# A shorter GELU chain on VectorE with the top-k piece in its gap, and more row sums on VectorE

## The chip, the core and the metric

The kernel runs on one core of a Trainium2 chip. The metric is the device time of one execution in microseconds (us), as the median of several runs. The engines named below are TensorE (PE, matrix products), VectorE (DVE), ScalarE (ACT), GpSimd (POOL, which here issues the gathers) and SyncE (SP, which here issues the loads of weights).

## What is computed

The layer has a mixer (a gated short convolution and a stick-breaking attention with 8 heads) and then a PEER block: each of the 512 tokens picks, for each of 8 heads, 16 experts out of 16384 by two top-16 searches over 128 keys each and one over the 256 sums of the two. That makes 128 experts per token. The part around the change is, cut to what matters:

```python
def expert_block(args):                      # 128 tokens at a time
    hb, ib, gb = args                        # hidden rows, 128 expert numbers, 128 gates per token
    u = u_tab[ib]                            # one row of 1024 per token and expert
    act = jax.nn.gelu(jnp.einsum('td,ted->te', hb, u))
    return jnp.einsum('te,ted->td', gb * act, v_tab[ib])
```

`jax.nn.gelu` is the tanh form, which equals a / (1 + exp(-B (a + A a^3))) with A = 0.044715 and B = 1.5958.

## The kernel before

The tokens are worked on in four tiles (j = 0 to 3) of 128. The 128 experts of a tile are 32 batches (b) of four. For each expert POOL gathers 128 rows of 8 KB, one per token: the u row and the v row side by side. The rows go into a ring of 10 slots, which grows by 4 wider places in tile 2. A gather waits until the row that last held its slot has been used up.

For each batch DVE takes four dot products of the gathered u rows with the hidden rows (L967), multiplies them with the gates (L973) and makes the argument of the exponential (L974 to L976). ACT takes the exponential (g_exp, in `batch`, L739), DVE adds one, takes the reciprocal and multiplies (L978 to L980); the result are the four coefficients `coef`. The v rows, scaled by the coefficients and summed, can then go two ways. On PE, ACT first copies the identity matrix scaled by a coefficient into `diag`, and PE multiplies it with the row into the PSUM tile `py` (L1280). On DVE, one operation multiplies the row and adds it to an accumulator (L991), which is added to `py` at batch 23 (`fold`). The list `BY_DVE` says how many of a batch's four rows go to DVE: the last ones of the batch. Before the change these are 39 rows of tile 0, 36 of tile 1 and none of tiles 2 and 3.

Each engine has its own program, and all programs are written out in one common order by `step(j, b, ...)`. A step calls parts that an engine has ahead of its batch (`before`), the batch, and the parts behind it (`after`). In tile 0 up to batch 24 and in tile 1 up to batch 24 other work is woven into the steps: up to batch 15 of tile 0 the input projections of the next 384 tokens (PE at L1067 and L1060; ACT evicts them; DVE convolves them at L811 to L818) and, from batch 6, the attention heads of the second tile; in batches 16 to 24 the gates, the branches and the output product; from batch 25 of tile 0 to batch 8 of tile 1 the 16 attention heads of tiles 2 and 3; from batch 9 of tile 1 their gates and outputs. An attention head is a chain over engines: logits on PE (L1080), Abs, Exp and Ln on ACT (the tile `sp`), additions and masking on DVE (L834, L836), two sums on PE (L1092, L1097), Exp on ACT, a mask on DVE (L852), values on PE (L1111). PE's order within a step is values, logits, projection, the rows of the batch, and then the sums of the head.

The top-k search of a head (the same 8 heads per tile) is cut into four pieces: `find_first` (begins at L899), `find_second` (L912), `choose` (L925) and `pick` (L938). One piece is done in each step, one head ahead of the batches that use it. Before the change the piece stands behind the whole batch on DVE, DVE's own row sums included. Once per four steps PE makes a query product for the next search (L1244) and its scores (L1255).

A helper `link` makes the next instruction of an engine wait for the one before it, where it reads its result. Each engine works strictly in order, so an instruction that waits holds everything behind it on that engine.

Of the kernel before, what the change touches and what calls it, by code (L numbers as in the profile page):

```python
# [22 lines left out]
ALU = mybir.AluOpType  # L23
ACT = mybir.ActivationFunctionType
# [6 lines left out]
TILES = SEQ // P  # L31
# [10 lines left out]
GELU_A = 0.044715  # L42
GELU_B = 1.5957691216057308
# [7 lines left out]
NBATCH = SEL // BATCH  # L51
# [3 lines left out]
SCRATCH = 4096  # L55

PRIME_AT, FOLD_AT, NORM_AT = 16, 23, 24
BY_DVE = [2 if b < 16 else 1 if b < FOLD_AT else 0 for b in range(NBATCH)]
BY_DVE += [0 if b < 1 else 1 if b < 9 else 2 if b < FOLD_AT else 0 for b in range(NBATCH)]
BY_DVE += [0] * (2 * NBATCH)  # L60
PAIR_AT = NORM_AT + 1

# [20 lines left out]
class Chain:  # L83
# [5 lines left out]
    def link(self, ins):  # L89
        self.k += 1  # L90
        ins.then_inc(self.sem, 1)
        self.eng.wait_ge(self.sem, self.base + self.k)


def hybrid_block(nc, xT, x, g1, cw, g2, gf, sk, weights, table, out):
    with ExitStack() as ctx:
        def sb(name, shape, dt=F32):
            return ctx.enter_context(nc.sbuf_tensor(name, shape, dt))

        def sem(name):  # L100
            return ctx.enter_context(nc.semaphore(name))
# [62 lines left out]
        g_arg = sb("g_arg", [P, 2, BATCH])  # L164
        g_exp = sb("g_exp", [P, 2, BATCH])
# [57 lines left out]
        arg_ready = sem("arg_ready")  # L223
        gexp_ready = sem("gexp_ready")
        coef_ready = sem("coef_ready")
# [28 lines left out]
        def by_dve(n):  # L254

            return BY_DVE[n]

        def by_dve_before(n):

            return sum(BY_DVE[:n])  # L260

        def by_pe_before(n):

            return BATCH * n - by_dve_before(n)

        def row_of(r):

            slot = PLACES[r][0]
            return rows[:, slot, :] if slot < RING else front[:, 2 * D * (slot - RING):2 * D * (slot - RING + 1)]
# [11 lines left out]
        def acc_of(j):  # L281

            return h2[:, (j + 1) % 2, :]

        def h2_of(j):

            return h2_last if j == TILES - 1 else h2[:, j % 2, :]

        def staging(j):

            return (x1[:, 0, :], h2[:, 1, :], h2[:, 0, :], x1[:, 1, :])[j]
# [71 lines left out]
        def step(j, b, batch, before, after):  # L363

            if b < 2:
                piece = (j, 1, 2 + b)
            elif b < 26:
                piece = (j, 2 + (b - 2) // 4, (b - 2) % 4)
            else:
                piece = (j + 1, (b - 26) // 4, (b - 26) % 4)  # L370
# [4 lines left out]
            def one_batch():  # L375
                if b == 0:
                    before.get("tile", nothing)(j)
                batch(j, b, b % 2)
                if piece[0] < TILES:
                    after.get("topk", nothing)(*piece)  # L380

            if asks:
                before.get("query", nothing)(*asked)
# [3 lines left out]
            if j == 0 and b < PAIR_AT:  # L387
# [12 lines left out]
                if 6 <= b < PRIME_AT:  # L400
                    attention(b - 6, units, 1, before, after, one_batch)
                else:
                    before.get("proj", nothing)(1, units)
                    one_batch()
                    after.get("proj", nothing)(1, units)
# [7 lines left out]
            elif j < 2:  # L413
# [6 lines left out]
                if j == 1:  # L420
# [8 lines left out]
                    if b in PAIR_OUTS:  # L429
                        before.get("pair out", nothing)(PAIR_OUTS[b])  # L430
                one_batch()
                after.get("values", nothing)(*stages[2])
                after.get("sums", nothing)(*stages[1])
# [126 lines left out]
        def _(eng):  # L560
            chain = Chain(eng, act_self)
            link = chain.link

            def activation(*a, **k):
                return nc.scalar.activation(*a, **k)  # L565
# [170 lines left out]
                    eng.wait_ge(nm_ready, HEADS * f + h + 1)  # L736
                    activation(esc[:], score[:], ACT.Exp, bias=nmax[:], accum_out=esum[:, 0:1]).then_inc(es_ready, 1)

            def batch(j, b, u):  # L739

                n = NBATCH * j + b
                eng.wait_ge(arg_ready, n + 1)
                activation(g_exp[:, u, :], g_arg[:, u, :], ACT.Exp, scale=-GELU_B).then_inc(gexp_ready, 1)
                eng.wait_ge(coef_ready, n + 1)
                if n >= 2:
                    eng.wait_ge(v_done, by_pe_before(n - 1))
                for s in range(BATCH - by_dve(n)):
                    activation(diag[:, BATCH * u + s, :], ident[:], ACT.Copy,
                               scale=coef[:, u, s:s + 1]).then_inc(diag_ready, 1)
# [15 lines left out]
            def last(j):  # L765
# [6 lines left out]
            eng.wait_ge(s_masks, 1)  # L772
            root_first = {"norm": lambda f: root(0) if f == 0 else None}
            program(batch,
                    before={"head": square, **root_first},
                    after={"head": head_scale, "proj": proj, "logits": attn, "weights": weights_of,
                           "values": attended, "gate units": gates, "root": root, "norm": norm, "query": query,
                           "residual": load_pair, "pair gates": pair_gates, "pair out": pair_out,
                           "pair root": pair_root, "pair norm": pair_norm, "scores": scores,
                           "softmax": softmax, "root of": root_of, "tile": store, "end": last})  # L780
# [4 lines left out]
        def _(eng):  # L785
            chain = Chain(eng, dve_self)
            link = chain.link
            dve = nc.vector
# [165 lines left out]
            def topk(f, h, p):  # L954
                (find_first, find_second, choose, pick)[p](f, h)

            def batch(j, b, u):

                n = NBATCH * j + b
                for s in range(BATCH):  # L960
                    if j > 0 and b == 0 and s == 2:
                        eng.wait_ge(v_done, by_pe_before(n))
                        dve.tensor_copy(staging(j - 1), py[:]).then_inc(py_copied, 1)
                    slot, lap, _ = PLACES[BATCH * n + s]
                    row = row_of(BATCH * n + s)
                    eng.wait_ge(row_in[slot], 16 * (lap + 1))
                    ins = dve.tensor_tensor_reduce(out=row[:, 0:D], in0=row[:, 0:D], in1=h2_of(j),  # L967
                                                   scale=1.0, scalar=0.0, op0=ALU.mult, op1=ALU.add,
                                                   accum_out=act[:, u, s:s + 1])
                link(ins)  # L970
                a, arg, co = act[:, u, :], g_arg[:, u, :], coef[:, u, :]

                dve.tensor_tensor(co, a, gate[:, j % 2, BATCH * b:BATCH * (b + 1)], ALU.mult)  # L973
                link(dve.tensor_tensor(arg, a, a, ALU.mult))  # L974
                link(dve.tensor_scalar(arg, arg, GELU_A, 1.0, ALU.mult, ALU.add))
                dve.tensor_tensor(arg, arg, a, ALU.mult).then_inc(arg_ready, 1)  # L976
                eng.wait_ge(gexp_ready, n + 1)
                link(dve.tensor_scalar(a, g_exp[:, u, :], 1.0, None, ALU.add))  # L978
                link(dve.reciprocal(a, a))
                dve.tensor_tensor(co, co, a, ALU.mult).then_inc(coef_ready, 1)  # L980
                for i in range(by_dve(n)):
                    s, k = BATCH - by_dve(n) + i, by_dve_before(n) + i
                    acc = acc_of(j)
                    row = row_of(BATCH * n + s)[:, D:2 * D]
                    if i == 0:
                        eng.wait_ge(coef_ready, n + 1)
                    if k == by_dve_before(NBATCH * j):
                        dve.tensor_scalar(acc, row, coef[:, u, s:s + 1], None, ALU.mult).then_inc(acc_done, 1)
                    else:
                        eng.wait_ge(acc_done, k)  # L990
                        dve.scalar_tensor_tensor(out=acc, in0=row, scalar=coef[:, u, s:s + 1], in1=acc,  # L991
                                                 op0=ALU.mult, op1=ALU.add).then_inc(acc_done, 1)
# [7 lines left out]
            def last(j):  # L1000
# [16 lines left out]
                    after={"head": head, "proj": proj, "logits": attn, "sums": sums, "weights": weights_of,  # L1017
                           "gates": gates, "topk": topk, "tile": scale_out, "end": last,
                           "pair branches": pair_branches})
# [3 lines left out]
        def _(eng):  # L1023
# [246 lines left out]
                    mm(py[:, 512 * half:512 * half + 512], ident[:], x1[:, j % 2, 512 * half:512 * half + 512],  # L1270
                       start=True, stop=False, skip_group_check=True)

            def batch(j, b, u):

                n = NBATCH * j + b
                for s in range(BATCH - by_dve(n)):
                    eng.wait_ge(diag_ready, by_pe_before(n) + s + 1)
                    row = row_of(BATCH * n + s)
                    for half in range(2):
                        ins = mm(py[:, 512 * half:512 * half + 512], diag[:, BATCH * u + s, :],  # L1280
                                 row[:, D + 512 * half:D + 512 * half + 512],
                                 start=False, stop=False, skip_group_check=True)
                    ins.then_inc(v_done, 1)
# [9 lines left out]
                    after={"logits": attn})  # L1293
# [50 lines left out]
```

## Time and profile before

| | |
|---|---|
| median of 3 runs | 1709.63 us (1707.36 to 1712.68) |
| profiled execution | 1710.55 us, span 1708.8 us |
| PE busy (matmul) | 1516.0 us, 89% of the span |
| DVE busy | 1197.8 us, 70% |
| ACT busy | 344.1 us, 20% |
| POOL busy | 635.7 us, 37% |
| read from HBM | 643.90 MB, 378 GB/s over the span |
| of this by the gathers' queue | 536.90 MB |

All times in views count from the start of the span. Busy shares are means over the whole span, and the stages of this kernel have different limits; a time is therefore looked for in the stage to which it belongs. A view of waits names what an instruction waited for, the chain of waits follows back from the last instruction to what released it, step by step. The granted clock of PE is given as a share of its full 2.4 GHz.

### The profile page before, as it was taken

To read this page: it belongs to the slowest core of one execution; us is meant where nothing else is said; L and a number is where in the kernel's file an instruction comes from. 1 tells how busy PE (TensorE), PEld (TensorE's weight loads), DVE (VectorE), ACT (ScalarE), POOL (GpSimd) and SP (SyncE) were. 2 spreads that over 40 slices of the span, in tenths; PEclk is the share of its full clock that TensorE was granted. 3 is DMA by queue.
4 is the path that set the end of the run, shared out by engine and by line. 5 is a ranking of instruction groups with operands and counts; after the bars stand their busy time and mean duration, and the time that the engine had idled before them with its cause. 6 is when DMAs were issued, how large, how long until landed. Compare 5 with 4: busy or idle time off the path is not lost.

```text
span 1708.8 us, 17676 instructions
## 1 busy us (share of the span) xinstructions
PE 1516.0 (89%) x5988; PEld 928.7 (54%) x5988; DVE 1197.8 (70%) x3408; ACT 344.1 (20%) x988; POOL 635.7 (37%) x520
## 2 busy tenths in 40 slices
PE   8898898999998999999989998989997777777777
PEld 7887465655754566667767554545453333333233
DVE  0302776877665777888788776877778777777774
ACT  1312111221111334332211211111121111111111
POOL 0000333333333333443433344545555445445440
PEclk9999999999999999999999999999999999999998
DMA  8456999878999999999999999999999999999994
GB/s 300 170 197 259 386 415 368 343 289 332 412 421 420 421 372 356 399 377 363 421 421 420 414 410 421 421 421 420 421 422 422 421 417 420 422 419 412 417 411 178
DMA packets 91594, 647.16 MB, mean 379 GB/s; under 512 B 10224, under 2 KB 12272, under 8 KB 13552
## 3 DMA queue, kind: packets, MB, share of 16 engines
q0 software_dynamic: 73728, 536.90, 76.8%
q1 hardware_dynamic: 15584, 103.37, 15.7%
q10 hardware_dynamic: 2192, 5.77, 0.9%
q8 instruction: 47, 0.77, 0.2%
q14 instruction: 43, 0.35, 0.1%
HBM read 643.90 MB, written 2.10 MB: 378 GB/s over the span
## 4 chain that ended last, share of the span: by engine, by line
PE 57%; DMA 26%; DVE 9%; POOL 3%; issue 2%; ACT 2%; POOLq 0%; DVEq 0%; ACTq 0%
DMA rows<-table,idx 23%; PE py L1280 22%; PE pf L1067 8%; PE px L1244 4%; DVE rows L967 3%; DMA front<-table,idx 3%; PE pf L1135 3%; PE pf L1185 3%; POOL rows L547 3%; PE pf L1060 2%; PE pf L1097 2%; PE pf L1080 2%; PE px L1215 2%; PE px L1111 2%; PE pf L1146 1%
## 5 line engine op out<-in xcount | busy, mean ns | idle before, releaser
L547 POOL DMA_INDIRECT rows<-table,idx x440 | 543.4, 1235 | 952.0 <-PE py L1280 644.2
L1280 PE MATMUL py<-rows,diag 128*128 128x512 f32 x1460 | 696.5, 630 | 131.0 <-ACT diag L565 130.8
L1280 PEld LDWEIGHTS py<-rows,diag 128*128 128x128 f32 x1460 | 286.4, 201 | 500.2 <-issue 325.3
L967 DVE CUSTOM_DVE_ANT_0 rows<-rows,h 128x1024 f32<-128x1024 f32 x348 | 411.0, 1222 | 85.3 <-DMA rows<-table,idx 84.3
L565 ACT ACTIVATE g_exp<-g_arg 128x4 f32<-128x4 f32 x128 | 26.2, 205 | 885.3 <-DVE g_arg L976 885.3
L1280 PE MATMUL py<-front,diag 128*128 128x512 f32 x288 | 136.2, 623 | 27.7 <-ACT diag L565 27.7
L565 ACT ACTIVATE diag<-ident,coef 128x128 f32<-128x128 f32 x437 | 141.7, 391 | 82.8 <-DVE coef L980 82.2
L1067 PE MATMUL pf<-front,wring 128*128 128x144 f32 (+1 forms) x640 | 146.9, 388 | 2.5 <-DVE front L796 2.5
L967 DVE CUSTOM_DVE_ANT_0 rows<-rows,front 128x1024 f32<-128x1024 f32 x92 | 110.2, 1223 | 40.6 <-DMA rows<-table,idx 40.3
L1067 PEld LDWEIGHTS pf<-front,wring 128*128 128x128 f32 x640 | 99.9, 190 | 44.6 <-issue 3.5
L547 POOL DMA_INDIRECT front<-table,idx x72 | 91.2, 1267 | 85.8 <-PE py L1280 51.1
L1280 PEld LDWEIGHTS py<-front,diag 128*128 128x128 f32 x288 | 55.6, 198 | 103.6 <-issue 64.3
L991 DVE SCALAR_TENSOR_TENSOR h<-rows,coef,h 128x1024 f32<-128x1024 f32 x73 | 93.8, 1285 | 2.6
L1244 PEld LDWEIGHTS px<-h2T,wring 128*128 128x128 f32 x640 | 74.0, 192 | 4.5 <-issue 3.8
L1244 PE MATMUL px<-h2T,wring 128*128 128x128 f32 x640 | 74.7, 275 | 0.0
L565 ACT ACTIVATE front<-pf 128x256 f32<-128x256 f32 (+4 forms) x51 | 26.9, 532 | 198.6 <-PE pf L1067 91.3
L834 DVE SCALAR_TENSOR_TENSOR sp<-pf,sp 128x256 f32<-128x256 f32 (+3 forms) x32 | 19.9, 622 | 63.6 <-ACT sp L565 63.6
L1135 PEld LDWEIGHTS pf<-front,wring 128*128 128x128 f32 x512 | 60.0, 197 | 2.7 <-issue 2.7
L1135 PE MATMUL pf<-front,wring 128*128 128x128 f32 x512 | 60.3, 280 | 0.0
L565 ACT ACTIVATE sp<-sp 128x128 f32<-128x128 f32 (+5 forms) x114 | 57.4, 504 | 2.6
L1185 PE MATMUL pf<-front,wring 128*128 128x256 f32 x256 | 56.6, 380 | 0.0
L565 ACT ACTIVATE sp<-pf 128x512 f32<-128x512 f32 (+3 forms) x72 | 35.6, 495 | 102.1 <-PE pf L1135 58.9
(162 smaller groups left out, 1501.7 us busy)
## 6 DMA issues: line engine op xcount, KB each, us to landing
wring<-weights SPq DMA_DIRECT2D x96, 1024.0 KB, 8.9
rows<-table,idx POOLq DMA_INDIRECT x440, 16.2
x<-x ACTq DMA_DIRECT2D x4, 512.0 KB, 7.6
front<-xT ACTq DMA_DIRECT2D x1, 1536.0 KB, 7.4
front<-table,idx POOLq DMA_INDIRECT x72, 20.9
sk_sb<-sk SPq DMA_DIRECT2D x1, 1024.0 KB, 19.2
out<-x ACTq DMA_DIRECT2D x2, 512.0 KB, 5.6
out<-h ACTq DMA_DIRECT2D x2, 512.0 KB, 7.8
```

The costliest lines, as they stand in the source:

```text
L547: nc.gpsimd.indirect_dma_start(out=row_of(SEL * j + at), out_offset=None, in_=table, in_offset=bass.IndirectOffsetOnAxis(ap=idx[:, j % 2, ...
L565: return nc.scalar.activation(*a, **k)
L967: ins = dve.tensor_tensor_reduce(out=row[:, 0:D], in0=row[:, 0:D], in1=h2_of(j), scale=1.0, scalar=0.0, op0=ALU.mult, op1=ALU.add, accum_o ...
L991: dve.scalar_tensor_tensor(out=acc, in0=row, scalar=coef[:, u, s:s + 1], in1=acc, op0=ALU.mult, op1=ALU.add).then_inc(acc_done, 1)
L1060: ins = mm(two_banks(u)[:, t // 2, 256 * (t % 2):256 * (t % 2) + 256], hT[:, c, P * t:P * t + P], w[:, c, :], start=(c == 0), stop=(c == D ...
L1067: ins = mm(two_banks(u)[:, half, 0:n], w[:, c, half * P:(half + 1) * P], hT[:, c, lo(g):lo(g) + n], start=(c == 0), stop=(c == DC - 1))
L1080: ins = mm(logit_banks(f, h)[:, m * P:(m + 1) * P], kT[r, h // 2, m * P:(m + 1) * P], qT[r, h // 2, col(f):col(f) + P], start=(m % 4 == 0) ...
L1097: ins = mm(logit_banks(f, h)[:, 0:m * P].rearrange("p (m n) -> p m n", n=P), neg_ones[:], src, start=False, stop=True, skip_group_check=True)
L1135: ins = mm(pf[:, 0, (2 * k + half) * P:(2 * k + half + 1) * P], w[:, c, half * P:(half + 1) * P], h_tile(f)[:, c, :], start=(c == 0), stop ...
L1185: ins = mm(pf[:, d % 2, 256 * half:256 * half + 256], w[:, c, half * P:(half + 1) * P], hT[:, c, P:3 * P], start=(c == 0), stop=(c == DC - 1))
L1244: ins = mm(query_bank(f, h)[:, t * P:(t + 1) * P], w[:, c, t * P:(t + 1) * P], h2T[:, c, :], start=(c == 0), stop=(c == DC - 1))
L1280: ins = mm(py[:, 512 * half:512 * half + 512], diag[:, BATCH * u + s, :], row[:, D + 512 * half:D + 512 * half + 512], start=False, stop=F ...
```

## The change

Three things are changed. The argument of the exponential is made by two fused operations on DVE instead of three, and ACT makes the whole factor 1 / (1 + exp(..)) by Exp, Ln and Exp; DVE then needs a single multiplication. The top-k piece of the step is moved into the batch, between the making of the argument and the wait for ACT's result. `BY_DVE` gives DVE 58 rows of tile 0 (three in batches 4 to 15, two in the others up to 22) and 44 of tile 1 (two in batches 1 to 22). The three `batch` functions take the piece as a fourth argument; PE's is otherwise unchanged.

```diff
-BY_DVE = [2 if b < 16 else 1 if b < FOLD_AT else 0 for b in range(NBATCH)]
-BY_DVE += [0 if b < 1 else 1 if b < 9 else 2 if b < FOLD_AT else 0 for b in range(NBATCH)]
+BY_DVE = [3 if 4 <= b < 16 else 2 if b < FOLD_AT else 0 for b in range(NBATCH)]
+BY_DVE += [2 if 1 <= b < FOLD_AT else 0 for b in range(NBATCH)]
 BY_DVE += [0] * (2 * NBATCH)
...
-                batch(j, b, b % 2)
-                if piece[0] < TILES:
-                    after.get("topk", nothing)(*piece)
+                batch(j, b, b % 2, piece if piece[0] < TILES else None)
...
                 eng.wait_ge(arg_ready, n + 1)
-                activation(g_exp[:, u, :], g_arg[:, u, :], ACT.Exp, scale=-GELU_B).then_inc(gexp_ready, 1)
+                g = g_exp[:, u, :]
+                link(activation(g, g_arg[:, u, :], ACT.Exp, scale=-GELU_B))
+                link(activation(g, g, ACT.Ln, bias=1.0))
+                activation(g, g, ACT.Exp, scale=-1.0).then_inc(gexp_ready, 1)
                 eng.wait_ge(coef_ready, n + 1)
...
                 dve.tensor_tensor(co, a, gate[:, j % 2, BATCH * b:BATCH * (b + 1)], ALU.mult)
-                link(dve.tensor_tensor(arg, a, a, ALU.mult))
-                link(dve.tensor_scalar(arg, arg, GELU_A, 1.0, ALU.mult, ALU.add))
-                dve.tensor_tensor(arg, arg, a, ALU.mult).then_inc(arg_ready, 1)
+                link(dve.scalar_tensor_tensor(out=arg, in0=a, scalar=GELU_A, in1=a, op0=ALU.mult, op1=ALU.mult))
+                dve.scalar_tensor_tensor(out=arg, in0=arg, scalar=1.0, in1=a, op0=ALU.add,
+                                         op1=ALU.mult).then_inc(arg_ready, 1)
+                if piece is not None:
+                    topk(*piece)
                 eng.wait_ge(gexp_ready, n + 1)
-                link(dve.tensor_scalar(a, g_exp[:, u, :], 1.0, None, ALU.add))
-                link(dve.reciprocal(a, a))
-                dve.tensor_tensor(co, co, a, ALU.mult).then_inc(coef_ready, 1)
+                dve.tensor_tensor(co, co, g_exp[:, u, :], ALU.mult).then_inc(coef_ready, 1)
```

## Rows read from the trace of the kernel before

**Rows 1.** Four stages: stretch, its length, busy us (instructions) by engine, clock, DMA.
```profile
254.00:433.00 179.00, 165.91 (x638) 101.89 (x637) 135.34 (x352) 36.30 (x100) 62.39 (x48) 0.94 0.86 333
433.00:600.00 167.00, 154.74 (x747) 101.39 (x746) 112.59 (x319) 34.99 (x94) 58.66 (x49) 0.96 1.01 421
600.00:760.00 160.00, 160.00 (x742) 102.31 (x741) 131.34 (x370) 58.60 (x150) 68.52 (x52) 1.00 0.97 374
860.00:1690.00 830.00, 696.16 (x2109) 357.69 (x2108) 631.99 (x1861) 142.29 (x468) 382.00 (x310) 0.95 1.00 415
```

**Rows 2.** Chain of waits, 640 to 760 us: start, us, engine, output, line.
```profile
680.38 5.35 PE py L1280 x12
...
691.55 5.35 PE py L1280 x12
...
711.34 3.57 PE px L1244 x32
```

**Rows 3.** Chain of waits, 270 to 440 us.
```profile
271.78 3.43 PE py L1280 x8
...
276.52 10.53 PE pf L1067 x32
...
369.67 1.22 DVE rows L967
...
374.38 0.16 DVE coef L973
...
376.35 6.33 PE py L1280 x8
```

**Rows 4.** Instructions in order, 688 to 696 us: start, us, engine, line, operation, idle.
```profile
688.66 0.16 DVE L973 TENSOR_TENSOR coef<-act,gate 128x4 f32<-128x4 f32 x1
...
688.93 0.17 DVE L975 TENSOR_SCALAR g_arg<-g_arg 128x4 f32<-128x4 f32 x1
...
690.18 0.99 ACT L565 ACTIVATE diag<-ident,coef 128x128 f32<-128x128 f32 x3 [0.64 <-DVE coef L980]
...
691.58 0.70 ACT L565 ACTIVATE sp<-pf 128x640 f32<-128x640 f32 x1 [0.26 <-PE pf L1080]
...
695.13 1.22 DVE L967 CUSTOM_DVE_ANT_0 rows<-rows,h 128x1024 f32<-128x1024 f32 x1
```

**Rows 5.** Instructions in order, 339 to 394 us: first of a piece, next behind it.
```profile
342.35 0.29 DVE L899 MAX8 tops<-px 128x8 f32<-128x128 f32 x1
...
344.01 0.28 DVE L845 TENSOR_SCALAR sp<-pf 128x128 f32<-128x128 f32 x1
...
378.42 0.42 DVE L925 MAX8 score<-cand 128x8 f32<-128x256 f32 x1
...
380.98 0.29 DVE L845 TENSOR_SCALAR sp<-pf 128x128 f32<-128x128 f32 x1
...
390.93 0.17 DVE L938 TENSOR_SCALAR cab<-ci 128x16 uint32<-128x16 uint32 x1
...
393.88 0.28 DVE L845 TENSOR_SCALAR sp<-pf 128x128 f32<-128x128 f32 x1
```

**Rows 6.** Instructions in order, 186 to 200 us: batch 0 of tile 0.
```profile
190.88 0.16 DVE L973 TENSOR_TENSOR coef<-act,gate 128x4 f32<-128x4 f32 x1
...
192.86 5.92 PE L1280 MATMUL py<-rows,diag 128*128 128x512 f32 x8 [6.02 <-ACT diag L565]
```

**Rows 7.** DVE's groups by line and shape: count, busy us, mean ns, idle before.
```profile
L991 DVE SCALAR_TENSOR_TENSOR h<-rows,coef,h 128x1024 f32<-128x1024 f32 x73 | 93.8, 1285 | 2.6
```

**Rows 8.** Two stretches of 7 us, columns as in Rows 1.
```profile
290.00:297.00 7.00, 2.66 (x18) 1.89 (x16) 6.49 (x17) 0.49 (x2) 4.61 (x3) 0.95 1.01 412
297.00:304.00 7.00, 6.83 (x12) 3.04 (x12) 6.76 (x17) 2.41 (x7) 0.93 (x1) 0.56 0.80 297
```

**Rows 9.** Gathers from 1450 to 1600 and 300 to 450 us: count, median us to landing.
```profile
rows<-table,idx POOLq DMA_INDIRECT x42, 21.8
...
rows<-table,idx POOLq DMA_INDIRECT x40, 7.8
```

More of the change, by code:

```diff
@@ L737, in softmax, with batch @@
                     activation(esc[:], score[:], ACT.Exp, bias=nmax[:], accum_out=esum[:, 0:1]).then_inc(es_ready, 1)
-            def batch(j, b, u):
+            def batch(j, b, u, piece):
                 n = NBATCH * j + b
                 eng.wait_ge(arg_ready, n + 1)
-                activation(g_exp[:, u, :], g_arg[:, u, :], ACT.Exp, scale=-GELU_B).then_inc(gexp_ready, 1)
+                g = g_exp[:, u, :]
+                link(activation(g, g_arg[:, u, :], ACT.Exp, scale=-GELU_B))
+                link(activation(g, g, ACT.Ln, bias=1.0))
+                activation(g, g, ACT.Exp, scale=-1.0).then_inc(gexp_ready, 1)
                 eng.wait_ge(coef_ready, n + 1)
@@ L955, in topk, with batch @@
                 (find_first, find_second, choose, pick)[p](f, h)
-            def batch(j, b, u):
+            def batch(j, b, u, piece):
                 n = NBATCH * j + b
@@ L1271, in start_tile, with batch @@
                        start=True, stop=False, skip_group_check=True)
-            def batch(j, b, u):
+            def batch(j, b, u, piece):
                 n = NBATCH * j + b
```

## The prediction

> **What bounds the kernel now.** I read the activity in slices and the table of stages first, then the chain of waits stage by stage, then the order of single instructions in two stages. The table of stages [rows 1] says where there is time to win. From 433 to 600 us and from 860 us on the DMA share is 1.00 to 1.01 at 415 to 421 GB/s: what arrives there sets the pace, and an engine that gets faster only waits longer for rows. Short of that rate are 254 to 433 us (333 GB/s) and 600 to 760 us (374 GB/s). Missing there, against 421, are 179 x 88/421 = 37 us and 160 x 47/421 = 18 us of transfer. No more than these 55 us can be won between 254 and 760 us; a gain or loss in these two stages moves the whole DMA-bound rest behind it.
>
> In the second of them TensorE (PE) is busy 160.00 of 160 us, and the chain goes from matmul to matmul: one step lasts 691.55 - 680.38 = 11.17 us, of which the three rows summed on PE are 5.35, or 1.78 each; every fourth step has a query product of 3.57 more [rows 2]. In the first, PE is busy 166 of 179 us, but the chain changes engine: through steps 4 and 5 it is PE alone (one row 3.43/2 = 1.72, a projection 10.53), while in later steps it runs PE, ScalarE (ACT), VectorE (DVE) and back. There the four dot products take 374.38 - 369.67 = 4.71 us and PE waits for the coefficients until 376.35 [rows 3].
>
> **The change part by part.** *Shorter chain on DVE.* Before, from the first small product to the coefficients being ready for ACT and for DVE's own sums took 690.18 - 688.66 = 1.52 us [rows 4]. Afterwards there are three small operations ahead of the piece and one behind it. The fused operation on 128x4 is not in the trace; the spacing of the neighbours is 0.27 for two [rows 4], and with a third of 0.10 I take 0.37 ahead of the piece and 0.20 behind it, 0.57 in all (bounds: 0.3 if all overlap, 0.9 if each costs 0.3). DVE thus saves 0.95 us in each of the 128 batches. ACT's two added operations (at most 0.99/3 = 0.33 each by the neighbouring 128x128 copies [rows 4]) end under the piece, of which the shortest has 344.01 - 342.35 = 1.66 us [rows 5]. Without a piece (tile 3, from batch 26 on) their cost shows, some 0.5 against the 0.95: a gain of 0.2 to 0.4 at the very end; I take 0.2.
>
> *The piece ahead of the coefficients.* The pieces are 1.66 (first search), 2.56 (choose) and 2.95 (pick) [rows 5]; the second search, an estimate, lies near the first at 1.78, which makes a mean of 2.24. The coefficients come P - 0.95 later than now: 0.7, 0.8, 1.6 or 2.0 us. Behind that wait stand, on ACT, the copies that make the diagonals, and after them the Abs, Exp and Ln of the attention head and the eviction of the projection; on PE, the rows and all its later products; on DVE, its own row sums; on the GpSimd queue, the gathers into those slots. SP's queue of weights is not passed.
>
> *Batch 0.* PE stands 6.02 us for the first diagonals [rows 6]. The piece there is choose: 190.88 + 0.57 + 2.56 = 194.0 for the start of the diagonals against 190.88 + 1.52 = 192.4 now, +1.6. The stage behind it is PE's own until about 275 us, so it stays.
>
> *Steps 4 and 5.* PE does one row less each, -2 x 1.72 = -3.4, in full, since PE is alone on the chain there.
>
> *Steps 6 to 15.* Here DVE has 0.95 less and one sum more. A sum is 1.285 [rows 7], so +0.3 per step. In steps 7, 9, 12 and 14 PE reaches its rows early and waits for the diagonals. That wait ends later by P - 0.95, PE then has one row instead of two, but the head's product behind them waits for DVE's end, which is 0.3 later: 4 x 0.3 = +1.2. Steps 10 and 11 both have a projection, PE is the bound between them, -1.7. In 15 PE gains 1.7 again, of which DVE's dot products of 16 get little; I count 0.7. Together -1.2. The bounds are -17 (all ten rows in full) and +3 (ten times 0.3).
>
> *Steps 16 to 22.* Seven more sums on DVE, 12 us less on PE: nothing, as this is the stage at 421 GB/s; what hides it is the DMA. If that cover were gone it would be -12.
>
> *The 16 head steps from 560 to 760 us* (batch 25 of tile 0 to batch 8 of tile 1; only the last eight have a sum added). PE falls to 11.17 - 1.78 = 9.4 in tile 1. But what is late next is a loop of DVE and ACT that the new order closes: dot products 4.71, chain 0.57, piece P, then ACT's diagonals and a small copy, about 1.0 until Abs (two rows; three take 691.58 - 690.18 = 1.40 with the wait for PE in it), then Abs to the next dot products 695.13 - 691.58 = 3.55 [rows 4]. That is 9.83 + P. Now the piece lies beside ACT's part; afterwards in series with it. Over four pieces the loop makes 39.3 + 8.95 = 48.3 us, and PE's four steps now make 4 x 11.17 + 3.57 = 48.25: PE's relief is used up entirely. In tile 0's steps, with four rows on PE and no sum on DVE, the loop is longer by two copies and shorter by the smaller head, so about as long. What does not average is the first batch of tile 1, where choose stands ahead of diagonals for which PE has finished everything else, +1.6, and the query steps, where PE still has 13.0 against the loop's 12.8, +0.2. Together +1.8, between -13 (eight rows at 1.72 in full) and +5 (each long piece's loss of 1.1 to 1.6 us kept, none given back by the short ones).
>
> *TensorE's clock.* PE was busy 2.66 of the 7 us before step 7's rows, and in the next 7 us the granted clock was 0.56, most of it at the lower level of 1.2 GHz [rows 8]. One such stretch costs 7 x 0.44 = 3.1 us of PE's work. I leave their number as it is. The Trainium skill, TensorE: Matmul & The Clock Gate, section "HAM oscillation — how this bites in real kernels", says that a PE which waits for its data again and again is throttled again and again and begins each burst slow; the trace agrees that far. By that rule less work for PE in a loop that PE does not set means more slow stretches, and with two more the sum below would be +5 instead of -1.
>
> *Tiles 2 and 3.* No row moves. Rows stay in their slots P - 0.95 longer, but a gather waits 21.8 us from issue to landing there, against 7.8 where the DMA has room [rows 9], so 14 us of queue cover at most 2. At the two tile boundaries I leave +0.3 (0 to 2).
>
> *Sum.* +1.6 - 3.4 - 1.2 + 0 + 1.8 + 0.3 - 0.2 = -1.1. The profiled execution itself took 1710.55 us (span 1708.8), 0.92 above the median of the runs, 1709.63. So 1709.4 on its own time, and 1708.5 on the median.
>
> **The rivals.** *A, PE's relief shows.* 160.00 of 160 us busy [rows 1] speaks for it, and that each wait named above might overlap more than I think. In full it is 1.72 x 12 = 20.6 in tile 0 up to step 15 and 13.7 in tile 1, against 1.6 lost in batch 0: 1709.6 - 33 = 1677. Against it: the loop of 9.83 + P holds 48.3 us, and in steps 7 to 15 the chain is on DVE. A partial form (steps 6 to 15 win half) ends near 1700. *B, later coefficients cost more than the rows give.* One mechanism: PE and ACT wait for the piece. Place: steps 7, 9, 12, 14 of tile 0 and the 16 head steps. Price: +5 instead of +1.8 in the head steps, and two more slow stretches of 3.1 in tile 0: 1708.5 + 3.2 + 6.2 = 1718. It decides from the point at which PE stands longer for a diagonal than the row it was spared, P - 0.95 over 1.72, which is so for pick only; for it speaks that PE already stands 4.3 of the 7 us before step 7 [rows 8], against it that choose and both searches stay under 1.72. *C, the longer hold starves the DMA* in the last 830 us: some 60 batches x 0.3 us would be 18, 1727; the 14 us of queue speak against it. *D, the change does not do what it says*, the three small operations on ACT being no faster: that alone would move 128 x 0.95 us on DVE, which lies under the DMA in two thirds of them; same time as the forecast.
>
> **How the numbers follow.** Between runs the kernel spread over 5 us, so about 0.3% (5 us) is what can be told from no change. Forecast with D: 0.46, no change, 1708.5, own range 1704 to 1714. A in full or in part: 0.32, faster. B: 0.19, slower. C: 0.03, slower. The range for 8 in 10 leaves out the lower half of A and C with the last of B: 1695 to 1719.
>
> **What would show each step.** Batch 0's first row sum on PE near 194.5 instead of 192.86; PE's start of step 6 about 2 us earlier than now; DVE idle for Ln before the head's addition, ACT's Abs directly behind its diagonals, and PE with gaps between 660 and 760 us, at steps of 11.5 and 12.4 to 12.8 in turn. From 860 us on, 415 to 421 GB/s as now. The forecast is wrong if PE is still gapless there at steps below 10.6, or if the stage from 254 to 433 us shrinks by more than 6 us.

## The result, and the profile after

The changed kernel takes 1717.57 us (median of six runs, 1714.55 to 1720.23), the kernel before beside it 1709.08 (six runs, 1707.36 to 1712.68). The ratio is 1.0048 with a 95% interval of 1.0034 to 1.0063: slower by 8.5 us, where 1708.5 and no change had been forecast. The profiled execution of the changed kernel took 1715.92 us (span 1714.2), that of the kernel before 1710.55 (span 1708.8). The two traces thus differ by 5.4 us; the other 3.1 come from where these two executions lie in their runs, 1.65 under the one median and 1.5 over the other. In the changed kernel's trace batch 0 begins 1.4 us earlier than in the other (189.50 against 190.88), so behind that point 6.8 us are lost.

Four stages of the changed kernel, as in [rows 1]: stretch, its length, busy us (instructions) of PE, PE's weight loads, DVE, ACT and POOL, granted clock, DMA share, GB/s.

```profile
254.00:433.00 179.00, 152.52 (x625) 98.17 (x624) 146.52 (x338) 38.65 (x114) 61.75 (x48) 0.90 0.89 342
433.00:600.00 167.00, 142.21 (x697) 93.90 (x696) 113.54 (x290) 36.66 (x109) 59.29 (x48) 0.94 1.01 420
600.00:760.00 160.00, 148.15 (x692) 94.42 (x691) 130.75 (x331) 60.39 (x165) 67.33 (x50) 0.98 0.94 362
860.00:1690.00 830.00, 709.76 (x2108) 363.57 (x2108) 588.88 (x1622) 170.49 (x622) 356.33 (x310) 0.93 1.00 415
```

PE's busy time falls by 13.4 us in the first stage and by 11.9 in the third. In the first stage the rate rises from 333 to 342 GB/s, worth 179 x 9/421 = 3.8 us. In the third it falls from 374 to 362, which is 160 x 12/421 = 4.6 us lost. The stages at 415 to 421 GB/s are as they were.

What the new order adds is plain in the waits of the changed kernel (waiting instruction, releaser, us in total, times, longest):

```profile
ACT diag L563 <- DVE coef L981: 253.2, 128, 8.0
DVE tops L900 <- PE px L1256: 54.1, 12, 8.0
```

and in the same lines of the kernel before:

```profile
ACT diag L565 <- DVE coef L980: 82.2, 127, 0.7
DVE tops L899 <- PE px L1255: 26.2, 10, 5.0
```

ACT waits 253.2 us instead of 82.2 for the coefficients. The first operation of a search waits 54.1 instead of 26.2 for PE's scores, and now the coefficients stand behind it.

Where the 6.8 us arise is read from the batches' first small products (L973 before, L974 after), each counted from that of batch 0, after minus before. The first two lines share the 1.7 us by which the changed kernel is ahead at batch 7: the +1.6 is read from the diagonals of batch 0. Traces of one and the same order differ in this too, by 1 to 2 us in most stages and by 2.7 in steps 7 to 15, where e9 below takes 135.56 us and e13, the same program up to there, 132.84.

| stretch | forecast | trace |
|---|---|---|
| batch 0 of tile 0 | +1.6 | +1.6 |
| steps 4 and 5 | -3.4 | -3.3 |
| steps 6 to 15 | -1.2 | +0.4 |
| steps 16 to 24 | 0 | -0.5 |
| 16 head steps, tile 0's | (with the next) | +4.4 |
| 16 head steps, tile 1's from batch 1 | +1.8 | +0.9 |
| tiles 1 to 3, up to the last rows | +0.3 | +1.6 |
| last rows on PE | -0.2 | +1.7 |
| sum | -1.1 | +6.8 |

Tile 0's line runs to the second batch of tile 1, with the +1.6 of the first one in it. The lines on steps 6 to 15 and on the last rows lie within what such traces differ by. The two on the head steps do not: seven traces below with the piece behind the batch and the old rows there, and the one of the kernel before, have 95.1 to 95.2 us for tile 1's line and 99.2 to 102.0 for tile 0's, the changed kernel 96.1 and 105.7.

### The profile page after: what moved, and what is told of

Same layout as the page of the kernel before. It is cut to its first block, busy times and chain, and to the rows that moved or that the text cites. A ratio compares the mean times of both kernels' runs of the same rounds, so it can differ in the third digit from the quotient of the medians.

```text
span 1714.2 us, 17337 instructions
## 1 busy us (share of the span) xinstructions
PE 1494.6 (87%) x5880; PEld 916.7 (53%) x5880; DVE 1162.6 (68%) x3051; ACT 383.6 (22%) x1217; POOL 614.9 (36%) x520
## 4 chain that ended last, share of the span: by engine, by line
PE 49%; DMA 26%; DVE 18%; ACT 4%; issue 2%; POOL 1%; DVEq 0%; POOLq 0%; ACTq 0%
PE py L1281 21%; DMA rows<-table,idx 20%; PE pf L1068 8%; DVE rows L968 6%; DMA front<-table,idx 6%; PE px L1245 4%; PE pf L1136 3%; PE pf L1186 2%; PE pf L1061 2%; ACT sp L563 2%; PE pf L1239 2%; ACT diag L563 1%; PE pf L1147 1%; PE pf L1200 1%; DVE h L992 1%
## 5 line engine op out<-in xcount | busy, mean ns | idle before, releaser
L545 POOL DMA_INDIRECT rows<-table,idx x440 | 531.4, 1208 | 957.3 <-PE py L1281 684.2
L1281 PE MATMUL py<-rows,diag 128*128 128x512 f32 x1352 | 663.1, 644 | 155.5 <-ACT diag L563 155.4
L1281 PEld LDWEIGHTS py<-rows,diag 128*128 128x128 f32 x1352 | 270.7, 205 | 505.7 <-issue 306.7
L563 ACT ACTIVATE g_exp<-g_arg 128x4 f32<-128x4 f32 x128 | 26.2, 205 | 770.2 <-DVE g_arg L976 770.0
L563 ACT ACTIVATE diag<-ident,coef 128x128 f32<-128x128 f32 x410 | 133.9, 391 | 253.2 <-DVE coef L981 253.2
L1281 PE MATMUL py<-front,diag 128*128 128x512 f32 x288 | 142.9, 650 | 29.1 <-ACT diag L563 29.1
L992 DVE SCALAR_TENSOR_TENSOR h<-rows,coef,h 128x1024 f32<-128x1024 f32 x100 | 128.5, 1285 | 3.8 <-DVE coef L981 0.3
L545 POOL DMA_INDIRECT front<-table,idx x72 | 82.3, 1144 | 100.4 <-PE py L1281 80.0
L968 DVE CUSTOM_DVE_ANT_0 front<-front 128x1024 f32<-128x1024 f32 x36 | 43.6, 1223 | 23.6 <-DMA front<-table,idx 23.6
```

The costliest lines, as they stand in the source:

```text
L545: nc.gpsimd.indirect_dma_start(out=row_of(SEL * j + at), out_offset=None, in_=table, in_offset=bass.IndirectOffsetOnAxis(ap=idx[:, j % 2, ...
```

## The experiments

My theory was that the order costs: the piece ahead of the coefficients closes a loop of DVE and ACT (O). Its rivals were that the added sums cost (S) and that ACT's two more operations cost (A; not the prediction's rival of that letter). The diffs are against the changed kernel, unless another run is named.

**One part at a time.** Run e1 has the new chain alone, with the piece behind the batch and the old 39 and 36 rows:

```diff
-BY_DVE = [3 if 4 <= b < 16 else 2 if b < FOLD_AT else 0 for b in range(NBATCH)]
-BY_DVE += [2 if 1 <= b < FOLD_AT else 0 for b in range(NBATCH)]
+BY_DVE = [2 if b < 16 else 1 if b < FOLD_AT else 0 for b in range(NBATCH)]
+BY_DVE += [0 if b < 1 else 1 if b < 9 else 2 if b < FOLD_AT else 0 for b in range(NBATCH)]
...
-                batch(j, b, b % 2, piece if piece[0] < TILES else None)
+                batch(j, b, b % 2, None)
+                if piece[0] < TILES:
+                    after.get("topk", nothing)(*piece)
```

> The kernel before with the new chain alone: two fused operations and one multiplication on VectorE, Exp, Ln and Exp on ScalarE, the piece behind the batch and 39 and 36 rows on VectorE as before. Theory O (the order: the loss comes from the piece ahead of the coefficients): no loss, 1706 to 1710 us. Theory S (the sums: VectorE has too many rows): no loss either, 1706 to 1710. Theory A (the added Ln and Exp on ScalarE delay the head's own Abs, Exp and Ln and the copies): slower by most of the 8 us, 1714 to 1718.

Measured: 1705.88 us (ten runs), ratio 0.9988 [0.9977, 0.9999], 2.5 us faster. The chain is no loss, as O and S had it, and A is out.

Run e2 has the old chain and the old rows with the piece in the gap, e3 the old chain with the piece behind and the 58 and 44 rows. The diff shows how both go back to the old chain:

```diff
-                link(activation(g, g_arg[:, u, :], ACT.Exp, scale=-GELU_B))
-                link(activation(g, g, ACT.Ln, bias=1.0))
-                activation(g, g, ACT.Exp, scale=-1.0).then_inc(gexp_ready, 1)
+                activation(g_exp[:, u, :], g_arg[:, u, :], ACT.Exp, scale=-GELU_B).then_inc(gexp_ready, 1)
...
-                dve.tensor_tensor(co, co, g_exp[:, u, :], ALU.mult).then_inc(coef_ready, 1)
+                link(dve.tensor_scalar(a, g_exp[:, u, :], 1.0, None, ALU.add))
+                link(dve.reciprocal(a, a))
+                dve.tensor_tensor(co, co, a, ALU.mult).then_inc(coef_ready, 1)
```

> The kernel before with the piece moved ahead of the wait for ScalarE, old chain, old rows on VectorE. Theory O: slower than the changed kernel, since the coefficients come a whole piece later (mean 2.24 us) and not a piece less 0.95: 1719 to 1726 us. Theory S: as before, 1707 to 1711. Theory A: as before.

> The kernel before with the new numbers of rows alone (58 and 44 on VectorE), old chain, piece behind the batch. Theory O: within 3 us of before, 1706 to 1712: steps 4 and 5 win 3.4, VectorE's longer steps lose about as much. Theory S: slower by the 8 us or more, since VectorE also lacks the shorter chain: 1717 to 1722. Theory A: as before.

Measured: e2 1742.14 us, ratio 1.0197 [1.0177, 1.0218]; e3 1722.08, ratio 1.0076 [1.0053, 1.0100]. Each costs by itself, 33.8 and 13.8 us, so O and S each hold only in part; e2 lies 16 us above the range that O gave for it. In e3 the nine added sums of steps 7 to 15 stretch them by 12.7 us, 9 x 1.285 = 11.6 by [rows 7]. The chain of waits of e3 shows why (start, us, engine, output, line):

```profile
374.47 1.14 DVE rows L967
375.65 0.16 DVE coef L973
...
377.17 1.30 DVE h L993
378.50 1.30 DVE h L993
379.82 1.28 DVE h L993
381.10 0.35 DVE score L925
...
384.71 1.65 PE pf L1094 x6
```

PE's head product waits for everything that DVE does since the dot products. A third sum stands whole in that row.

Run e4 is the changed kernel with the old rows, e8 with the piece behind the batch:

> The changed kernel with the old numbers of rows (39 and 36) on VectorE. Theory O: as slow as the changed kernel or slower by the 3.4 us that steps 4 and 5 no longer win: 1717 to 1721 us. Theory S: back at 1707 to 1711. Theory A: 1715 to 1719.

> The changed kernel with every piece behind the batch: new chain and new rows, no gap. Theory O: 1704 to 1709 us, since no piece delays a coefficient; VectorE then waits some 0.7 us per batch for ScalarE. Theory S: 1716 or more, since VectorE has the same rows and waits in addition.

Measured: e4 1727.41 us, ratio 1.0107 [1.0086, 1.0128]; e8 1714.79, ratio 1.0038 [1.0023, 1.0053]. Neither was expected: e4 lies 6 us above O's range and further above the others', e8 between those of O and S. With e1 and the changed kernel that makes a square, in us against the kernel before, all with the new chain:

| | old rows | 58 and 44 rows |
|---|---|---|
| piece behind the batch | -2.5 (e1) | +5.7 (e8) |
| piece in the gap | +19.1 (e4) | +8.5 |

The gap costs 21.6 with the old rows and 2.8 with the new ones. The sums cost 8.2 without the gap and give 10.6 back with it. Neither part has a price of its own.

**Where the gap costs.** In e5 the first search stays behind the batch, in e6 every piece of the 16 head steps does, in e7 both (the diff is e7's):

```diff
-                batch(j, b, b % 2, piece if piece[0] < TILES else None)
+                inside = piece[2] != 0 and not ((j == 0 and b >= 25) or (j == 1 and b < 9))
+                batch(j, b, b % 2, piece if inside and piece[0] < TILES else None)
+                if piece[0] < TILES and not inside:
+                    after.get("topk", nothing)(*piece)
```

> The changed kernel, but the first search (find_first), which waits for TensorE's scores, stays behind the batch; the other three pieces stay in the gap. Theory O in its first part (the first search makes the coefficients wait for TensorE; 3.5 us seen around 985 us): 1712 to 1715 us. If only the head steps count: 1716 to 1719. Theory S: no difference to the changed kernel, 1716 to 1719.

> The changed kernel, but in the 16 head steps (batch 25 of tile 0 to batch 8 of tile 1) every piece stays behind the batch. Theory O in its second part (piece in series with ScalarE's Abs, Exp and Ln; 5.3 us seen from 560 to 760 us): 1711 to 1714 us. If only the first search counts: 1716 to 1719. Theory S: no difference, 1716 to 1719, since VectorE's rows are unchanged.

> Both of the last two together: the piece is in the gap only outside the 16 head steps, and only if it is not the first search. Theory O: the two parts add up, what is left is tile 0's gain of 1.8 us: 1706 to 1710 us. Theory S: 1716 to 1719.

Measured: 1717.57, 1717.28 and 1715.76 us; ratios 1.0047 [1.0028, 1.0065], 1.0050 [1.0032, 1.0067] and 1.0038 [1.0023, 1.0054]. All three stay beside the changed kernel's, and O in its first form falls: taking the piece out of the very steps in which it closes the loop wins nothing. The traces show two effects that cancel. In e6 the steps from batch 25 of tile 0 to batch 1 of tile 1 lose 3.0 us less, and the eight of tile 1 take 98.1 us instead of 96.1, as their added sums are now in DVE's row. In e5 tile 0's head steps lose 2.8 less, and its batches from 14 on lose 3.8 more.

**Where the sums cost, and where they gain.** The next runs have the new chain and the piece behind, as e1, against which the diff stands. In e9 only steps 4 and 5 get a third row; e10 takes one row off DVE in batches 6 to 15 besides; e11 has the old rows in tile 0 and the new ones in tile 1:

```diff
-BY_DVE = [2 if b < 16 else 1 if b < FOLD_AT else 0 for b in range(NBATCH)]
+BY_DVE = [3 if 4 <= b < 6 else 2 if b < 16 else 1 if b < FOLD_AT else 0 for b in range(NBATCH)]    # e9
+BY_DVE = [3 if 4 <= b < 6 else 2 if b < 6 else 1 if b < FOLD_AT else 0 for b in range(NBATCH)]     # e10
```

> The new chain, every piece behind the batch, the old rows on VectorE but for steps 4 and 5 of tile 0, which have three instead of two. Theory V (in steps 4 and 5 TensorE alone sets the pace, in steps 6 to 15 VectorE lies in series with it): 3.4 us faster than the new chain alone, 1701 to 1704 us. If a sum more on VectorE costs in any step: 1706 to 1709.

> The run before this one, with one sum on VectorE in steps 6 to 15 of tile 0 where it has two. Theory V: each of the ten steps becomes shorter by up to a sum of 1.27 us, 1690 to 1698 us. If TensorE's added rows (1.72 us each) then set the pace: 1702 to 1712 us.

> The new chain, every piece behind the batch, old rows in tile 0 and the new ones (44) in tile 1. By the trace of the run with no gap, which lost 3.6 us in batches 1 to 8 of tile 1: 1708 to 1711 us. If the loss by the new rows is all tile 0's: 1704 to 1707.

Measured: e9 1703.41 us, ratio 0.9965 [0.9951, 0.9979]; e10 1703.88, 0.9972 [0.9959, 0.9985]; e11 1711.50, 1.0009 [0.9998, 1.0020]. Steps 4 and 5 are worth 3.5 us beside e1. Tile 1's rows, which take 13.7 us off PE, cost 3.6 us (by the ratios) to 5.6 (by the times) beside e1 instead of gaining: PE's gapless stage is balanced against DVE's block, and each added sum lengthens that block. In e11's trace the chain of waits runs there on DVE and ACT, and the step from 683.81 to 695.71 us takes 11.90, where PE's own 11.17 [rows 2] had set it. e10 moves the other way and gains nothing either. Its first stage reads

```profile
254.00:433.00 179.00, 174.00 (x717) 108.75 (x716) 120.76 (x313) 44.73 (x132) 62.81 (x48) 1.00 0.88 346
```

with PE busy for 174 of 179 us: there PE sets the pace instead of DVE. In steps 7 to 15 the traces have 134.4 us with one row on DVE (e10), 132.8 to 135.6 with two (e9, e13) and 143.5 with three and no gap (e8): one and two come out alike, three cost.

Run e12 is e1 with three rows and the piece in the gap in batches 4 to 15 of tile 0 alone:

> The new chain; in batches 4 to 15 of tile 0 the changed kernel's three rows on VectorE with the piece in the gap, everywhere else the old rows and the piece behind the batch. Theory V with the sums lying beside ScalarE's and TensorE's part once the piece is in the gap: as the changed kernel until batch 16 (1.5 us slower there than the new chain alone) and no loss later, 1705 to 1709 us. If the piece in the gap costs here what it costs with the old rows (6 us): 1711 to 1714.

Measured: 1706.02 us, ratio 0.9985 [0.9976, 0.9994]. e9, timed beside the same runs of the kernel before, is 2.6 us faster (1703.41). With the gap the third sum no longer costs the 8 to 11 us of the traces without it, but it gains nothing in steps 6 to 15, and takes back most of what steps 4 and 5 give. The traces alone hide this, as e12's is of the fastest of its ten runs (1703.23).

**The gap elsewhere.** e13 is e9 with the gap from batch 25 of tile 1 on, e14 the same without the first search, e15 is e9 with the gap in the 16 head steps alone (the line in which they differ):

```diff
+                inside = (j == 1 and b >= 25) or j > 1                          # e13
+                inside = piece[2] != 0 and ((j == 1 and b >= 25) or j > 1)      # e14
+                inside = (j == 0 and b >= 25) or (j == 1 and b < 9)             # e15
```

> The kernel of steps 4 and 5 (new chain, three rows on VectorE in these two steps, otherwise old rows, 1703.4 us), with the piece in the gap only from batch 25 of tile 1 on, where no other work is woven into the steps but searches and queries. If the later coefficients still cost in the stage that runs at the DMA's rate, as the traces of the changed kernel (1.8 us lost from batch 9 of tile 1 to the end, where the runs without a gap win 3) suggest: 1706 to 1709 us. If the DMA's queue covers them, as was predicted: 1702 to 1705.

> The same, but the first search, which waits for TensorE's scores, behind the batch. If the loss of the run before this one is that wait (the coefficients of batch 26 stood 8 us for it): back at 1702 to 1705 us. If it is each piece's own length: as the run before.

> The kernel of steps 4 and 5 with the piece in the gap only in the 16 head steps, old rows there (none and one on VectorE). Loop theory (piece, diagonals, Abs, Exp and Ln in series): 9.9 + P against 12.1 to 12.3 per step with three or four diagonals, and the first search's wait: 1711 to 1716 us, 8 to 13 slower, as the traces with the old rows in the changed order show (13 us from 560 to 770 us). If those 13 us came from a disturbance that the earlier stages left behind: 1703 to 1706.

Measured, against 1709.95 for the kernel before: e13 1703.10, ratio 0.9961 [0.9948, 0.9974]; e14 1702.57 (one of its six runs took 3929.52 us and is left out of the ratio; the others have 1701.92), 0.9952 [0.9937, 0.9968]; e15 1714.46, 1.0029 [1.0018, 1.0041]. From batch 25 of tile 1 on, most of it paced by the DMA, the gap costs nothing, with the first search in it or without. In the head steps it costs some 11 us with the old rows: the loop is there. By the traces e15 loses 10.9 us in these steps, 4.4 of them in tile 0's line as the changed kernel, and the changed kernel 5.3 in all: its fewer rows on PE in tile 1, each with a diagonal less on ACT, pay for about half.

**What remains is PE alone.** If only steps without a wait for DVE profit, the first four should as well. e16 is e9 with three rows in batches 0 to 5 (diff against e9):

```diff
-BY_DVE = [3 if 4 <= b < 6 else 2 if b < 16 else 1 if b < FOLD_AT else 0 for b in range(NBATCH)]
+BY_DVE = [3 if b < 6 else 2 if b < 16 else 1 if b < FOLD_AT else 0 for b in range(NBATCH)]
```

> The kernel of steps 4 and 5 with three rows on VectorE in batches 0 to 3 of tile 0 as well. If TensorE alone sets the pace in these steps too: up to 4 x 1.72 = 6.9 us faster, 1696.5 to 1700. If the DMA, which runs at 420 GB/s until 250 us, sets it: no change, 1702 to 1705.

Measured: 1696.13 us (1694.08 to 1696.76), ratio 0.9916 [0.9903, 0.9928], 13.8 us faster than the kernel before and faster than the changed one. Against e13, timed beside the same runs of the kernel before, the gain is 7.0 us, and four rows at 1.72 are 6.9 (e13 has the late gap besides, which cost nothing). Two stages of e16 (columns as above):

```profile
193.00:254.00 61.00, 60.88 (x253) 43.55 (x254) 53.10 (x113) 9.28 (x29) 25.54 (x20) 0.97 1.01 421
254.00:433.00 179.00, 166.33 (x665) 104.20 (x665) 139.34 (x339) 43.02 (x127) 60.98 (x46) 0.94 0.90 359
```

In the first the DMA is at 421 GB/s and PE busy throughout. The gain shows in the second, at 359 GB/s against e9's 343: 179 x 16/421 = 6.8 us.

## Why the prediction was wrong, step by step

**Right: batch 0, steps 4 and 5, the stages that the DMA paces.** Batch 0 in order in the changed kernel (start, us, engine, line, operation, idle before and its releaser), for [rows 6]:

```profile
189.50 0.16 DVE L974 TENSOR_TENSOR coef<-act,gate 128x4 f32<-128x4 f32 x1
...
192.61 0.69 ACT L563 ACTIVATE diag<-ident,coef 128x128 f32<-128x128 f32 x2 [1.96 <-DVE coef L981]
```

From the first product to the diagonals it takes 192.61 - 189.50 = 3.11 us against 1.52, the +1.6 of the sum. Steps 4 and 5 gave 3.3 of 3.4 us, and e9 confirms them alone. Nothing came of steps 16 to 24, and e13 found the late gap free.

**Wrong: the 16 head steps, +1.8 on record, +5.3 measured.** The loop itself was right. The chain of waits in tile 1 runs on DVE and ACT alone:

```profile
685.40 1.14 DVE rows L968
...
690.02 0.16 DVE coef L974
...
690.37 0.29 DVE tops L913
...
692.31 0.17 DVE coef L981
692.50 0.69 ACT diag L563 x2
...
693.36 0.60 ACT sp L563
...
695.51 0.84 DVE sp L835
...
696.87 1.14 DVE rows L968
```

One turn is 696.87 - 685.40 = 11.47 us with the second search, where the formula 9.83 + P had 11.6. It averages out in tile 1, where PE needs less than the loop in each step but the one with a query: 96.1 us against 95.2. e15 shows by itself that the gap costs there. What failed is the sentence on tile 0, "about as long". It carried the averaging over to steps in which PE has four rows. PE's rows there, in the kernel before (columns as for batch 0):

```profile
569.09 7.13 PE L1280 MATMUL py<-rows,diag 128*128 128x512 f32 x16
579.87 7.13 PE L1280 MATMUL py<-rows,diag 128*128 128x512 f32 x16
591.23 7.13 PE L1280 MATMUL py<-rows,diag 128*128 128x512 f32 x16
602.59 7.13 PE L1280 MATMUL py<-rows,diag 128*128 128x512 f32 x16
...
617.52 7.13 PE L1280 MATMUL py<-rows,diag 128*128 128x512 f32 x16
```

and in the changed one:

```profile
565.74 7.13 PE L1281 MATMUL py<-rows,diag 128*128 128x512 f32 x16
577.93 7.13 PE L1281 MATMUL py<-rows,diag 128*128 128x512 f32 x16 [1.33 <-ACT diag L563]
589.29 7.13 PE L1281 MATMUL py<-rows,diag 128*128 128x512 f32 x16
601.43 7.13 PE L1281 MATMUL py<-rows,diag 128*128 128x512 f32 x16 [0.71 <-ACT diag L563]
...
616.36 7.13 PE L1281 MATMUL py<-rows,diag 128*128 128x512 f32 x16
```

The distances were 10.78, 11.36, 11.36 and 14.93 and are now 12.19, 11.36, 12.14 and 14.93. Two steps of four lose 1.4 and 0.8, and the other two give nothing back, since PE's own work makes their length. That is the bound named on record as "+5 (each long piece's loss of 1.1 to 1.6 us kept, none given back by the short ones)", true for tile 0.

**Wrong: steps 6 to 15, -1.2 on record, +0.4 measured.** I let PE's relief show where two projections stand side by side and added 0.3 elsewhere. From the projection of step 6 to that of step 7 the chain ran before

```profile
276.52 10.53 PE pf L1067 x32
...
297.17 6.66 PE py L1280 x8
...
303.83 0.67 PE pf L1092 x6
...
306.81 10.53 PE pf L1067 x32
```

and now runs

```profile
273.52 10.53 PE pf L1068 x32
...
292.47 0.29 DVE tops L913
...
294.46 1.29 DVE h L992
295.78 1.30 DVE h L992
297.10 1.28 DVE h L992
...
299.43 1.65 PE pf L1093 x6
...
304.71 10.53 PE pf L1068 x32
```

PE's rows have left the chain, and the piece and three sums on DVE have come into it: 31.19 us instead of 30.29. e3 shows the sums in series. One trace does not settle 1.6 us here; e12 does, whose third row and gap end 2.6 us behind e9 instead of ahead.

**Missed, by chance: the very end, -0.2 on record.** The short chain came out as forecast in sign, 1.38 us instead of 1.52 from the last products to the diagonals, but the last rows on PE (the table's last line but one) ran longer:

```profile
1699.22 8.83 PE L1281 MATMUL py<-rows,diag 128*128 128x512 f32 x16 [2.79 <-ACT diag L563]
```

against 7.13 in the kernel before, at a granted clock of 0.84 (1698 to 1709 us) instead of 1.00 (1695 to 1703). PE had stood 2.79 us ahead of them instead of 1.14. I had left the clock out of that term. But the 1.7 us are not the change's: e1, with the piece behind the batch and the old rows, has the long rows too, and e9, whose program ends as e1's does, has not, behind the same wait:

```profile
1688.69 7.13 PE L1283 MATMUL py<-rows,diag 128*128 128x512 f32 x16 [2.78 <-ACT diag L565]
```

Of the 18 traces, 13 have a wait of 2.77 to 2.80 us there, and six of these have the long rows; of the five with 1.08 to 1.14 none has. Without these 1.7 us the changed kernel's trace loses 5.1, and the head steps alone 5.3.

**The rivals.** B gave 1718 and its +5 in the head steps, and both came close; but it had 6.2 us from slow stretches of PE in tile 0 too, where steps 6 to 15 show +0.4 in all. Its condition, a piece longer than the row PE is spared, was the wrong one: in tile 0's head steps no row is spared at all. The prediction's A holds in steps 0 to 5 (e9, e16) and fell in tile 1 by e11 and in steps 6 to 15 by e12. C fell by e13. D did not occur: DVE's chain is shorter, and e1 shows that alone to be worth 2.5 us.

**The clock.** From 254 to 433 us the granted clock was 0.94 before, 0.90 in the changed kernel, 0.86 in e3 with the sums alone and 1.00 in e10, which gives PE more to do: less work for PE in a stage that it does not set, more of that stage at 1.2 GHz. The Trainium skill, TensorE: Matmul & The Clock Gate, section "HAM oscillation — how this bites in real kernels", has a PE that waits for its data throttled again and again, and the traces agree. So B's slow stretches did come: 179 x 0.04 = 7.2 us of PE's work, where B had 6.2. The time shows less of them, as DVE holds part of the chain and the kernel before has such stretches as well. In step 6, shown above, it loses 3.2 us to one in the rows (6.66 against 3.43 [rows 3]), and the changed kernel 2.3 in the head's three products, which take 4.40 us at 0.50 from 299.43 on, against 2.12 at 1.00 before.

**Open.** Why traces of one order differ by 1 to 3 us in a stage, and the last rows by 1.7, was not traced to a cause. The +1.6 of tiles 1 to 3 may be more than chance: from batch 9 of tile 1 to the last products the three traces with the new chain and every piece in the gap there (the changed kernel, e4, e6) take 934.5 to 935.5 us, the eight of the new chain with no gap there 930.3 to 932.0, and e13, whose gap begins at batch 25, 931.6. Some 3 us may thus lie in batches 9 to 24 of tile 1, which no run tried alone. Whether DVE can take a fourth row in batches 0 to 5 was not tried.

## What to carry to other kernels

A gapless PE doesn't mean that PE's work can be taken away for a gain: where engines hand a batch round in a loop, each step lasts as long as the slowest loop through it, and relief counts only in steps whose chain holds no other engine (here 1.72 us for every row moved in steps 0 to 5, nothing in steps 6 to 15 and a loss in tile 1). Long and short steps average only where the other engine can run ahead in the short ones, so the price of a wait is summed step by step as the longer of two lengths. Work put ahead of a result on an engine that works in order lengthens every loop that passes through that result, even if it fills an idle gap of its own engine (11 us in the head steps with the old rows, nothing from batch 25 of tile 1 on). Two changes to one loop have no price each: the rows moved cost 8.2 us without the gap and gave 10.6 with it.

## What the runs showed of the hardware that was not expected

A stage at the full DMA rate can still hide work of PE that counts: from 193 to 254 us 420 to 421 GB/s flowed in the kernel before, in e9 and in e16, yet four rows fewer on PE there won 7.0 us (e16 against e13), collected in the next stage. PE's last 16 products took 7.13 us in some traces and 8.83 in others, behind the same wait and with the same program at the end (e9, e1). The fused operation on 128x4, which no row of before showed, took 0.16 us, as long as the plain product beside it.
